# Loading the adaLN modulation weights in two parts in a one-core hybrid decoder step

**Trace summary.** The page is one execution under the profiler, slowest core; times in us unless marked ns, Lnnn a source line. Parts: engine busy times, 40 slices in busy tenths (PEclk is TensorE's granted clock), DMA queues, the critical chain, the costliest instruction groups (busy, mean ns, idle before and its releaser), DMA issues.

```text
span 1257.3 us, 10423 instructions
## 1 busy us (share of the span) xinstructions
PE 946.1 (75%) x2845; PEld 406.8 (32%) x2845; DVE 780.5 (62%) x1612; ACT 192.7 (15%) x575; POOL 545.5 (43%) x570
## 2 busy tenths in 40 slices
PE   3467999907567699698977777777877777777796
PEld 0025564403323332585322222222222222222231
DVE  2210998993232478486766766676687666766645
ACT  0002010115300100112111111011111110111012
POOL 0000000180200000055777777777777777777760
PEclk8867999856787699798999999999999999999998
DMA  9897899872788482479999999999999999999992
GB/s 315 344 356 239 296 321 319 290 244 83 251 271 284 150 260 90 164 262 341 400 409 409 409 410 409 409 410 409 409 409 411 409 409 409 409 409 409 406 390 95
DMA packets 141720, 412.74 MB, mean 328 GB/s; under 512 B 14667, under 2 KB 21584, under 8 KB 138580
## 3 DMA queue, kind: packets, MB, share of 16 engines
q0 software_dynamic: 76032, 276.86, 55.8%
q1 hardware_dynamic: 51700, 113.81, 26.6%
q10 hardware_dynamic: 13938, 21.47, 5.0%
HBM read 405.90 MB, written 6.25 MB: 328 GB/s over the span
## 4 chain that ended last, share of the span: by engine, by line
DMA 28%; POOL 20%; PE 20%; DVE 14%; issue 9%; SPq 5%; ACT 3%; ACTq 1%; DVEq 0%; PEldq 0%; POOLq 0%
POOL ring L518 20%; PE bank L557 13%; DMA ring<-in_expert_v,idx 11%; DMA ring<-in_expert_u,idx 9%; DMA ring<-in_w_ada 5%; DVE ra L1306 4%; PE bank L560 4%; DVE w L1310 3%; DMA ring<-in_cache_k 2%; SPq L424 2%; SPq L423 2%; DVE ring L1619 2%; PE bank L568 2%; ACTq L1133 1%; ACT ra L1104 1%
## 5 line engine op out<-in xcount | busy, mean ns | idle before, releaser
L560 PE MATMUL bank<-ring,mix 128*128 128x512 f32 (+1 forms) x1056 | 516.1, 616 | 132.4 <-DMA ring<-in_expert_v,idx 124.4
L1619 DVE CUSTOM_DVE_ANT_0 ring<-ring,bank 128x1024 f32<-128x1024 f32 x256 | 311.9, 1220 | 173.2 <-DMA ring<-in_expert_u,idx 172.0
L560 PEld LDWEIGHTS bank<-ring,mix 128*128 128x128 f32 (+1 forms) x1056 | 178.8, 186 | 461.9 <-DMA ring<-in_expert_v,idx 314.4
L518 POOL DMA_INDIRECT ring<-in_expert_u,idx x264 | 250.6, 949 | 127.5 <-issue 68.3
L518 POOL DMA_INDIRECT ring<-in_expert_v,idx x264 | 250.3, 948 | 92.6 <-issue 63.1
L1208 ACT ACTIVATE mix<-cst,small 128x128 f32<-128x128 f32 (+1 forms) x264 | 92.2, 391 | 260.8 <-PE bank L560 239.0
L557 PE MATMUL bank<-ht,ring 128*128 128x264 f32 x512 | 121.6, 399 | 2.4 <-PE bank L557 1.7
L557 PE MATMUL bank<-ring,ht 128*128 128x512 f32 (+1 forms) x240 | 108.9, 603 | 2.6 <-ACT ht L1152 1.5
L557 PEld LDWEIGHTS bank<-ht,ring 128*128 128x128 f32 x512 | 100.1, 197 | 23.1 <-issue 5.7
L474 POOL TENSOR_TENSOR small<-small 128x1 f32<-128x1 f32 (+1 forms) x9 | 5.0, 550 | 215.7 <-DVE small L360 215.7
L486 POOL TENSOR_SCALAR ht<-r,small 128x256 f32<-128x256 f32 x8 | 4.3, 559 | 213.5 <-ACT small L1020 213.5
(11 more groups left out here) (299 smaller groups left out, 706.1 us busy)
## 6 DMA issues: line engine op xcount, KB each, us to landing
ring<-in_cache_k SPq DMA_DIRECT2D x128, 256.0 KB, 3.8
ring<-in_cache_v SPq DMA_DIRECT2D x128, 256.0 KB, 3.3
ring<-in_w_ada SPq DMA_DIRECT2D x12, 2048.0 KB, 9.1
ring<-in_w_in ACTq DMA_DIRECT2D x5, 2048.0 KB, 12.7
ring<-in_w_query SPq DMA_DIRECT2D x4, 2048.0 KB, 8.9
ring<-in_expert_u,idx POOLq DMA_INDIRECT x264, 13.2
ring<-in_expert_v,idx POOLq DMA_INDIRECT x264, 13.2
ring<-in_w_in SPq DMA_DIRECT2D x2, 2048.0 KB, 9.3
```

The source lines that it names most:

```text
L518: nc.gpsimd.indirect_dma_start(ring_t[:, col(g_in):col(g_in) + DM], None, table, bass.IndirectOffsetOnAxis(tok[:, n * PK + k:n * PK + k + ...
L560: return nc.tensor.matmul(out, lhsT, rhs, start=False, stop=False, skip_group_check=True)
L1619: E.op(v.tensor_tensor_reduce(out=u, in0=u, in1=h2, scale=1.0, scalar=0.0, op0=ALU.mult, op1=ALU.add, accum_out=w[:, k:k + 1]), "u_slot_free")
```

**Starting point.**

| what | before |
|---|---|
| median time of three runs | 1261.42 us |
| profiled execution, time and span | 1259.14 us, 1257.3 us |
| TensorE (PE) busy | 946.1 us, 75% |
| VectorE (DVE) busy | 780.5 us, 62% |
| GpSimd (POOL) busy | 545.5 us, 43% |
| ScalarE (ACT) busy | 192.7 us, 15% |
| read from HBM, mean rate | 405.90 MB, 328 GB/s |

**Task.**

```
sh1, sc1, g1, sh2, sc2, g2 = split((silu(c) @ w_ada + b_ada)[:, None, :], 6)
h = standardize(x) * (1 + sc1) + sh1
aq, ak, av, mq, mk, mv, mo, mi, mf = split(h @ w_in)          # w_in: 1024 x 3592
attn = MoBA attention (prompt: 256 rows; 8 samples over 2048 cached rows each, paged K and V)
mem  = mLSTM over 2 chunks of 128 rows (prompt) and one step (samples), with a causal convolution
x  = layer_norm(ALPHA * x + g1 * (concat(attn * beta_a, mem * beta_m) @ w_out), ln1)
h2 = standardize(x) * (1 + sc2) + sh2
f  = PEER: top-16 of 16384 experts per head, 8 heads, rows of expert_u and expert_v gathered
y  = layer_norm(ALPHA * x + g2 * f, ln2)
```

**Patch.** Four blocks of `w_ada` (the first third, `sh1` and `sc1`) go into all four ring slots ahead of the projections. Blocks 11 to 18 carry the other two thirds; 11 and 12 are issued by ScalarE's queue after the last two projections, the other six and both blocks of `w_out` by SyncE's between V chunks, and TensorE multiplies them behind V chunks 1 to 4 and 9 to 12. The small inputs and the bias rows go from SyncE's queue to ScalarE's. The transposes of the input come ahead of the modulation's result, into banks of their own, and VectorE scales the second tile of 128 rows. The K loop on VectorE is unrolled. Each quad of V results is read out on its own, and the scratch of the convolution moves from slot 0 to `MOD`.

```diff
...
-        E8 = ring[:, 0, 0:2048].rearrange("p (c n) -> p c n", c=8)
-        TAP = ring[:, 0, 2048:4096].rearrange("p (c n) -> p c n", c=8)
+        E8 = MOD[:, 0:2048].rearrange("p (c n) -> p c n", c=8)
+        TAP = E8
...
-        BO, BQ = 19, 21
-        SLOT = [n % 2 for n in range(BQ + 2)] + [3, 2]
+        BI, BA, BO, BQ = 4, 11, 19, 21
+        SLOT = [0, 1, 2, 3] + [n % 2 for n in range(4, BQ + 2)] + [3, 2]
+        ADA = [(0, n) for n in range(4)] + [(1 + n // 4, BA + n) for n in range(8)]
+        ADA_BANK = (0, 4, 7)
 
         def block_sem(n):
-            return (f"slot{n % 2}", 16 * (n // 2 + 1)) if n < BQ + 2 else (f"late{n % 2}", 16)
+            if n in (2, 3):
+                return f"first{n}", 16
+            if n < BQ + 2:
+                return f"slot{n % 2}", 16 * (n // 2 if n >= 4 else 1)
+            return f"late{n % 2}", 16
+
+        def free_at(n):
+
+            return n - 3 if n < 6 else n - 1
...
+            def ada(n, third, k):
+                if n >= 4:
+                    q.wait_ge(sems("blocks_used"), free_at(n))
+                load(ring[:, SLOT[n], :].rearrange("p (k n) -> p k n", k=2),
+                     w_ada[:, 2 * k:2 * k + 2, third * 2048:(third + 1) * 2048], block_sem(n)[0])
...
-            for n in range(12):
-                if n >= 2:
-                    q.wait_ge(sems("blocks_used"), n - 1)
-                load(ring[:, SLOT[n], :].rearrange("p (k n) -> p k n", k=2),
...
-                if n == 0:
-                    load(MOD[0:9, :], A["b_ada"].partition_broadcast(9), "bada_in")
-                    load(Xv[:, 0:2, :], A["x_prompt"].rearrange("o (t p) d -> (o p) t d", p=P), "x_in")
-                    load(Xv[0:NB, 2, :], A["x_sample"].rearrange("b o d -> (b o) d"), "x_in")
-                if n == 1:
...
+            w_o = A["w_out"].rearrange("o (k p) n -> (o p) k n", p=P)
+            for n in range(4):
+                ada(n, 0, n)
             for j in range(2):
-                weights(12 + j, w_in, j)
...
-            q.wait_ge(sems("rel_ready"), 1)
-            q.dma_start(rel.rearrange("h (j c) n -> (h j) c n", c=AH),
-                        RA[:, 4096:4096 + RPITCH].unsqueeze(1).broadcast_to([P, AH, RPITCH])).then_inc(sems("rel_out"), 16)
-            q.wait_ge(sems("rel_out"), 16)
-            skew = bass.AP(rel.tensor, P - 1, [[RPITCH - 1, P], [P * RPITCH, AH], [1, 2 * P]])
-            q.wait_ge(sems("cwT_ready"), 1)
-            load(RA[:, 0:2048].rearrange("p (h n) -> p h n", h=AH), skew, "rel_in")
...
             q.wait_ge(sems("ptab_in"), 16)
-            def page_in(pool, j, g, entry):
+            q.wait_ge(sems("blocks_used"), 4)
...
-            for quad in range(2):
...
-                        q.wait_ge(sems("kv_used"), i * 4 + (16 + 8 * quad + j + 1))
-                        for g in range(8):
-                            page_in(A["cache_v"], j, g, i * 8 + (64 * quad + 16 * (g // 2) + 2 * j + g % 2))
+                        page_in(A["cache_k"], j % 2, g, i * 32 + (j * 8 + g))
+
+            def values_in(c):
+
+                q.wait_ge(sems("kv_used"), 17 + c)
+                for g in range(8):
+                    page_in(A["cache_v"], c % 2, g, 64 * (c // 8) + 16 * (g // 2) + 2 * (c % 8) + g % 2)
+
+            for c in range(16):
+                values_in(c)
+                if c in (3, 4, 5, 6, 10, 11):
+                    n = {3: 13, 4: 14, 5: 15, 6: 16, 10: 17, 11: 18}[c]
+                    ada(n, 1 + (n - BA) // 4, (n - BA) % 4)
+                elif c in (12, 13):
+                    weights(BO + c - 12, w_o, c - 12)
...
+            q.wait_ge(sems("ada_out"), 12)
+            q.dma_start(mods[0:1, 2 * DM:], MOD[8:9, 2 * DM:]).then_inc(sems("mods_out"), 16)
             q.wait_ge(sems("kv_used"), 34)
             q.wait_ge(sems("mods_out"), 16)
...
+            def ada(i):
+
+                third, n = ADA[i]
                 block_in(n)
-                if n == 8:
-                    E.wait("ada_out", 4)
                 for kk in range(2):
-                    k = 2 * (n % 4) + kk
...
                 E.op(m, "ada_mm")
                 used()
...
+            for i in range(4):
+                ada(i)
+            for t in range(2):
+                x_T(t, lambda k, rows: bank[2 + 3 * t + k // 4][:, (k % 4) * rows:(k % 4 + 1) * rows])
+            x_T(2, lambda k, rows: bank[7][:, 256 + k * rows:256 + (k + 1) * rows])
+            E.wait("ada_out", 4)
...
+            E.wait("xT_out", 3)
+            q.wait_ge(sems("setup_seen"), 1)
...
+                    if vh[0] == 8:
+                        E.wait("ada_out", 4)
+                        clear(4)
                     q.wait_ge(sems(f"kv{c % 2}"), 128 * (NB + vh[0] // 2 + 1))
                     for pg in range(2 * c, 2 * c + 2):
                         for b in range(4):
                             m = acc(bank[7 - 3 * quad][32 * b:32 * b + AH, :], LTv[:, 4 * quad + b, pg * 8:pg * 8 + 8],
                                     ring[:, 2 + c % 2, (2 * b + pg % 2) * N:(2 * b + pg % 2 + 1) * N])
                     E.op(m, "kv_used")
+                    if vh[0] == 9:
+                        q.wait_ge(sems("vo0_ready"), 1)
+                    if vh[0] in (1, 2, 3, 4):
+                        ada(3 + vh[0])
+                    elif vh[0] in (9, 10, 11, 12):
+                        ada(vh[0] - 1)
                     vh[0] += 1
...
+            load(Xv[:, 0:2, :], A["x_prompt"].rearrange("o (t p) d -> (o p) t d", p=P), "x_in")
+            load(Xv[0:NB, 2, :], A["x_sample"].rearrange("b o d -> (b o) d"), "x_in")
             E.wait("setup_mm")
             E.op(a.activation(silT, bank[7][:, 0:72], ACT.Exp, scale=-1.0), "pre_exp")
+            load(MOD[0:9, :], A["b_ada"].partition_broadcast(9), "bada_in")
+            load(RA[0:NBUCK + 1, 2048:2048 + RPITCH + PG], A["onehot"], "tab_in")
+            load(tab[0:NBUCK, :], A["rel_bias_table"], "tab_in")
+            load(ptab[0:1, :], A["page_table"].rearrange("b n -> (b n)").unsqueeze(0), "ptab_in")
...
+            E.wait("xT")
+            for k in range(KT):
+                m = a.activation(HTv[:, k, 0:P], bank[2 + k // 4][:, (k % 4) * P:(k % 4 + 1) * P],
+                                 ACT.Identity, scale=scT1[:, 9 * k + 8:9 * k + 9], bias=shT[:, 9 * k + 8:9 * k + 9])
+            E.op(m, "xT_out")
+
+
+            q.wait_ge(sems("rel_ready"), 1)
+            q.dma_start(rel.rearrange("h (j c) n -> (h j) c n", c=AH),
+                        MIX[:, 0:RPITCH].unsqueeze(1).broadcast_to([P, AH, RPITCH])).then_inc(sems("rel_out"), 16)
...
-                q.wait_ge(sems("blocks_used"), n - 1)
-                q.dma_start(ring[:, SLOT[n], :].rearrange("p (k n) -> p k n", k=KT),
-                            w[:, :, j * N:(j + 1) * N]).then_inc(sems(block_sem(n)[0]), 16)
+            def weights(n, src, k):
+                q.wait_ge(sems("blocks_used"), free_at(n))
+                q.dma_start(ring[:, SLOT[n], :].rearrange("p (k n) -> p k n", k=k), src).then_inc(sems(block_sem(n)[0]), 16)
...
                 if j < 5:
-                    weights(14 + j, w_in, j + 2)
-                elif j == 5:
-                    weights(BO, w_o, 0)
+                    weights(BI + 2 + j, w_in[:, :, (j + 2) * N:(j + 3) * N], KT)
+                else:
+                    weights(BI + 2 + j, w_ada[:, 2 * (j - 5):2 * (j - 4), 2048:4096], 2)
+                if j == 1:
+                    q.wait_ge(sems("rel_out"), 16)
+                    q.wait_ge(sems("cwT_ready"), 1)
+                    skew = bass.AP(rel.tensor, P - 1, [[RPITCH - 1, P], [P * RPITCH, AH], [1, 2 * P]])
+                    load(RA[:, 0:2048].rearrange("p (h n) -> p h n", h=AH), skew, "rel_in")
...
-                    weights(BO + 1, w_o, 1)
...
+            def ada_out(third):
+
+                E.wait("ada_mm", 4)
+                for g in range(4):
+                    c = slice((4 * third + g) * N, (4 * third + g + 1) * N)
...
+            ada_out(0)
...
+            for k in range(KT):
+                E.op(v.tensor_scalar(HTv[:, k, P:2 * P], bank[5 + k // 4][:, (k % 4) * P:(k % 4 + 1) * P],
+                                     scT1[:, 9 * k + 8:9 * k + 9], shT[:, 9 * k + 8:9 * k + 9], ALU.mult, ALU.add),
+                     "xT_out" if k == KT - 1 else None)
...
+            E.wait("setup_mm", 2)
+            E.op(v.tensor_copy(MIX[:, 0:RPITCH], bank[1][:, 0:RPITCH]), "rel_ready")
+            E.op(v.tensor_copy(cwT, bank[0][:, 0:240]), "cwT_ready")
+            E.wait("setup_mm")
+            E.op(v.tensor_copy(BT, bank[4][:, 0:P]), "setup_seen")
...
+                if c == 0:
+                    ada_out(1)
                 E.wait("m_rows")
...
+                if c == 0:
+                    q.wait_ge(sems("kv_used"), 26)
+                    values_out(0, "vo0_ready")
+
+            ada_out(2)
...
-            for e in range(2):
...
+            values_out(1, "vo_ready")
...
```

(161 more changed lines are left out.)

**Forecast.** The prediction took the w_ada stream to bound the kernel ahead of the projections. It summed 1261 - 59 (front) + 3 (K stretch) + 22 (behind it) = 1227 us, and predicted 1226 us, range 1205 to 1247 us.

**After the run.** Change in run time: -3.3%.

The changed kernel takes 1217.82 us (median of four runs, 1216.11 to 1219.75) against 1258.99 us for the kernel before in the same comparison: a ratio of 0.9671, 95% interval 0.9637 to 0.9705, 41 us less. The profiled execution took 1219.75 us, with a span of 1217.9 us, 39.4 us under the span before. The forecast was 1226 us.

What follows compares the result with a forecast made beforehand.

Steps and rivals of the forecast that it cites:

- The front: Ahead of the first projection: deferring two thirds of w_ada, a shorter way to the projection and the queue gain about 59 us.
- the two thirds: Ahead of the projections: the two later thirds of w_ada cost 48 us on the path.
- the shorter way from the last product to the first projection: Early input transposes and scaling on two engines cut 19.7 us to 10 to 12 us, about 9 us gained.
- the queue: At the front: the small inputs leave SyncE's queue, which may give another 2 us.
- The K stretch: VectorE's K loop moves forward whole and can't shrink; bias rows and 2 MB more of weights put 3 us back.
- The V stretch: Behind the K loop: late blocks' products, two late additions and longer waits for V put 22 us back.
- the term for the products: Behind the K loop: eight late blocks take 16 to 29 us of TensorE, a third of it in existing waits.
- The term for the shared transfers: Behind the K loop: a block delays the V chunk behind it in the same queue; no size of its own.
- longer waits for V: Behind the K loop: TensorE waits longer for V chunks; part of the 22 us put back, not sized separately.
- The room in the transfers: Between 275 and 451 us: 177 us at 295 GB/s would move about 15 MB more than was moved.
- The strongest way to the other side: Eight blocks and w_out each stop TensorE 6 us plus products, some 85 us, near 1290 us; slower by over 0.5%: 0.03.

Runs made afterwards that it cites:

- another with the same front: Changed kernel with all twelve w_ada blocks ahead of the projections again and w_out back on ScalarE's queue: 1240.76 us, ratio 0.9845 to the kernel before.

**Why the prediction was right, and where its reason was off.**

**The main cause.** The kernel is faster because 16 MB of modulation weights no longer stand between its start and the first projection. With only this deferral undone the kernel took 1245.54 us instead of 1217.82 us, so the deferral is worth 28 to 30 of the 41 us (by the medians and by the ratios to the kernel before). The other 11 to 13 us come from the rest of the change: in that run the first projection still started at 87.6 us instead of 103.8 us. Of these 16 us, 11 lie between the last product of the modulation and the first projection, where the input is now transposed before the modulation is known and scaled by two engines. The small inputs on the other queue and the four slots for the first blocks share what is left, 5 us in this run and 1.4 us in another with the same front; they were not separated.

**The front (right, 59 us forecast, 59.6 us measured).** The prediction took 48 us for the two thirds, 9 us for the shorter way from the last product to the first projection, and 2 us for the queue. The first projection moved from 103.82 to 44.21 us: the last product ended 48.7 us earlier, and the way behind it shrank by 10.9 us, from 19.7 to 8.8 us. The queue shows little: the products of the first third ended at 35.4 us instead of 36.1 us. That chain held nothing else, so all of it arrived at the first K multiplication, 59.4 us earlier.

**The K stretch, VectorE's loop over the K chunks (right).** VectorE is busy for 141 us of it, before and after, so it only moved forward. The prediction put 3 us back there, and 2.3 us were lost.

**The V stretch, all that follows the K loop (near in size, wrong in its main reason).** The prediction put back 22 us and named TensorE's in-order products first: 16 to 29 us of them, a third hidden in waits. From the end of the K stretch to the end of the span 17.7 us were given back, 12.5 us of them in the two mLSTM chunks. But with the late products all but removed and the transfers kept, the kernel took 1212.46 us, 2 to 5 us less, and the chunks still took 63.2 us against 54.4 us before the change. With the transfers removed and all products kept, it took 1204.61 us, 12 to 13 us less, and the chunks took 55.8 us. Removing both gave 1204.9 us. The step that failed is the term for the products: two thirds of 16 to 29 us were forecast, and their removal gave 2 to 5 us, though the eight blocks took 15.8 us of TensorE. The term for the shared transfers, which the prediction left in the "longer waits for V", is 12 to 13 us, and 8 to 10 us where the products are left out too. The room in the transfers was real on the average of the whole stretch, but the late blocks were not spread over that average. Four of them pass in the mLSTM chunks, where TensorE already waited for V: 22.6 MB instead of 14.9 MB, and a V page takes 6.7 us to land instead of 3.3 us.

That the size came out near is in part luck. The products cost less than forecast and the transfers more, a store beside `w_out` cost what the prediction did not name, and another part of the change made the mLSTM chunks shorter: with the deferral undone they took 50.7 us, 3.7 us less than before the change.

**Why the waits alone misled.** Listed by waits, the mLSTM chunks lost only 2.6 us more to V than before the change (17.3 us against 14.7 us), and 8 us of products stood in line, which seems to convict the products. But products and transfers act on the same waits. With the transfers gone and the products kept, the waits fell to 7.8 us, so the transfers held 9.5 us of them; with the products gone too, they rose to 9.1 us. And some 6 us less of products did not make TensorE 6 us less busy: with the transfers kept it was 3.0 us less, at a granted clock of 0.74 instead of 0.80.

**Not in the prediction: a store beside w_out.** The prediction named `w_out` only as something that TensorE would wait for. The change also issues it behind V chunks 12 and 13, and a store on ScalarE's queue that stands in the chain then waits 7.4 us instead of 3.7 us. With the deferral undone, putting `w_out` back to its early place took the time from 1245.54 to 1240.76 us and that wait from 7.55 to 4.3 us. The Trainium skill's page "DMA: Bandwidth & Descriptors", section "Issuing engines are not separate DMA queues", says that transfers started from different engines run on the same 16 DMA engines and interleave; the trace agrees, as the store on one queue waited 7.4 us with a 2 MB block of `w_out` issued 2.8 us before it on another, against 3.7 us without.

**The strongest way to the other side did not happen.** It had each late block and both blocks of `w_out` stop TensorE for a whole transfer, with a time near 1290 us. TensorE showed no wait for a late block at all: each had landed before it was multiplied, 17 us or more after it was issued. What was late were the V chunks behind them.

**What to carry to other kernels.**

When a load moves off the front into a stretch with idle transfers, look for the part of that stretch where an engine already waits for data: the moved bytes are paid for there, whatever the average rate says (here 7.3 MB in the mLSTM chunks cost 11.0 us). The products that go with them cost less than they last, here 3.3 to 3.7 us for some 6 us; leave out the transfer and the product in separate runs before believing a sum of waits. And whatever else is issued in the new place, such as a weight that used to come early, can hold up a store on another queue that sits in the chain.

**What the runs showed of the hardware that was not expected.**

Taking TensorE's work away did not shorten TensorE's busy time by as much. With the late products removed and their transfers kept it ran 266 matmuls in the mLSTM chunks instead of 312, but the mean granted clock there was 0.74 instead of 0.80, and its busy time fell only from 48.1 to 45.1 us. With the transfers removed in both runs, the granted clock was 0.81 instead of 0.85 without the products. Two V chunks of the run with the products removed and the transfers kept, in the view by stretch (stretch, length, PE busy, PEclk, DMA share, GB/s):

```profile
297.64:301.20 3.56, 3.56 (x17) 0.50 0.99 408
...
288.50:290.30 1.80, 1.80 (x17) 1.00 0.95 390
```

The same 16 matmuls take 3.6 us at a granted clock of 0.50 (1.2 GHz) and 1.9 us at 1.00 (2.4 GHz). The slow one came behind a wait of 5.4 us for V, as did two others behind waits of 4.4 and 4.3 us.

With the deferral undone the mLSTM chunks took 50.7 us, and 50.9 us with `w_out` at its early place too, less than the 54.4 us before the change, with the same V chunks. In the changed program, where the loop over V chunks is unrolled, SyncE issues the eight pages of one in 5.98 us when nothing holds it up, 0.75 us each; before, in the loop, pages of V followed each other by 0.90 us, and these issues make up two thirds of its chain of waits from 341 to 366 us. That this is the reason was not tried.
